# Latent attention: projections of all heads ahead of one stream of 32 block pairs

## The edit

All heads are projected before any attention, with two PSUM banks for each kind. The host lays the weights out anew: the rotary columns of two heads stand together on 128 partitions, once as they are and once with the halves swapped, so that one product with the cosines, one with the signed sines and a sum on GpSimd give the rotated queries of two heads; the key's columns are doubled, in two tiles that are zero for the other head's half. The position tables are made on 128 partitions. The 32 pairs of a long and a short block form one stream, the longest blocks first: scores, maxima and exponentials come in three chunks a pair, and the scores of pair j + 1 are issued between the turns and the products of pair j. The weights are not divided: V has a column of ones, the product's 129th column is the sum, and the output is multiplied by its reciprocal. The output then has queries on partitions, and eight of its blocks at a time are turned by TensorE into place.

```diff
-        pe.wait_ge(S["ml_qc"], n + 1)
+    for tb in range(4):
+        for h in range(4):
+            n = 4 * tb + h
+            if n >= 2:
+                pe.wait_ge(S["ml_qc"], n - 1)
+            mms(pe, k.bank(h % 2), [(a.wuq[:, kc, h * 128:(h + 1) * 128], a.c_qnT[:, kc, tbs])
+                                    for kc in range(2)]).then_inc(S["ml_q"], 1)
...
+            mms(pe, k.bank(2 + h % 2), [(a.wukv[:, kc, h * 256:h * 256 + 128], a.c_kvnT[:, kc, tbs])
+                                        for kc in range(2)]).then_inc(S["ml_kn"], 1)
...
+            mms(pe, k.bank(4 + h % 2), [(a.c_kvnT[:, kc, n * 128:(n + 1) * 128], vcol[:, kc])
+                                        for kc in range(2)]).then_inc(S["ml_v"], 1)
+            if h % 2 == 1:
...
+                for x in range(2):
+                    c0 = 512 + 256 * pr + 128 * x
+                    ins = mms(pe, k.bank(6 + x), [(a.wuq[:, kc, c0:c0 + 128], a.c_qnT[:, kc, tbs]) for kc in range(2)])
+def dve_rope(k, v, a, n, tbs):
+    v.tensor_tensor(out=a.A[n % 2], in0=k.bank(6), in1=a.cos[:, tbs], op=ALU.mult)
+    v.tensor_tensor(out=a.B[n % 2], in0=k.bank(7), in1=a.sin[:, tbs], op=ALU.mult).then_inc(k.S["ml_rt"], 1)
+def ml_blocks(j):
+    return 15 - j // 4, j // 4
+def pe_mla_scores(k, pe, a, j, c):
...
+    k0 = 1024 if c == 1 else 0
+    k1 = 1024 if c == 0 else (i + 1) * 128
+    col0 = 512 * ml_bank_s(j) if c == 2 else 0
+    if j >= 1:
+        pe.wait_ge(S["ml_p"], 3 * (j - 1) + c + 1)
...
+def pe_mla_pv(k, pe, a, j, r):
...
+    o = k.bank(7)[:, 256 * r:256 * r + 129]
+    mms(pe, o, [(PT[:, b, :], a.V[:, b, j % 4, 0:129]) for b in range(i + 1)]).then_inc(S["ml_o"], 1)
+def pe_mla_attn(k, pe, a):
...
+    for j in range(NPAIR):
+        pe_mla_turn(k, pe, a, j, 0)
+        if j % 4 == 0 and j >= 4:
+            pe_mla_out_turn(k, pe, a, j // 4 - 1, ml_t(j, 3))
+        if j + 1 < NPAIR:
+            pe_mla_scores(k, pe, a, j + 1, 0)
+            pe_mla_scores(k, pe, a, j + 1, 1)
+        pe_mla_turn(k, pe, a, j, 1)
+        pe_mla_pv(k, pe, a, j, 1)
+        pe_mla_turn(k, pe, a, j, 2)
+        if j + 1 < NPAIR:
+            pe_mla_scores(k, pe, a, j + 1, 2)
+        pe_mla_pv(k, pe, a, j, 0)
+def act_mla_attn(k, act, a):
...
+    for j in range(NPAIR):
...
+        act.copy(out=a.PTB[j % 2][:, 0:8, :],
+                 in_=k.bank_bf(5 + t % 2).rearrange("p (c t) -> p c t", t=128)).then_inc(S["ml_pta"], 1)
+        if j + 1 < NPAIR:
+            act_mla_exp(k, act, a, j + 1)
+def dve_mla_out(k, v, a, j, r):
...
+    v.reciprocal(out=a.rinv[r], in_=o[:, 128:129]).then_inc(V.sem, V.up())
     v.wait_ge(V.sem, V.n)
+    v.tensor_scalar(out=a.o[q % 2][:, r, h, :], in0=o[:, 0:128], scalar1=a.rinv[r][:, 0:1], scalar2=None,
+                    op0=ALU.mult).then_inc(S["ml_oc"], 1)
+def dve_mla_attn(k, v, a):
+    dve_mla_max_long(k, v, a, 0)
+    dve_mla_max_short(k, v, a, 0)
+    for j in range(NPAIR):
+        if j % 4 == 0 and j >= 4:
+            dve_mla_mix(k, v, a, j // 4 - 1, ml_t(j, 3))
+        if j + 1 < NPAIR:
+            dve_mla_max_long(k, v, a, j + 1)
+        dve_mla_turned(k, v, a, j, 1)
+        dve_mla_out(k, v, a, j, 1)
+        dve_mla_turned(k, v, a, j, 2)
+        if j + 1 < NPAIR:
+            dve_mla_max_short(k, v, a, j + 1)
+        dve_mla_out(k, v, a, j, 0)
+    dve_mla_mix(k, v, a, 7, 3 * NPAIR + 7)
```

More of the change, by code:

```diff
@@ L958, in __init__ @@
         M = k.M
+        m0 = M.top
+        tab = k.mixT[:, 0:4, :].rearrange("p h t -> p (h t)").bitcast(F32)
+        self.cos, self.sin = tab[:, 0:T], tab[:, T:2 * T]
+        self.krE = M.new("ml_krE", (T,), BF16)
+        self.krO = M.new("ml_krO", (T,), BF16)
+        self.negmask = M.new("ml_negmask", (128,), BF16)
+        self.pcoln = M.new("ml_pcoln", (2, 2), F32)
+        m1 = M.top
         self.c_qnT = M.new("ml_cq", (2, T), BF16)
         self.c_kvnT = M.new("ml_ckv", (2, T), BF16)
[L961 to L971, removed]
-        self.prow = M.new("ml_prow", (256,), F32, parts=2)
[L973 to L978, removed]
+        self.A = [M.new("ml_A%d" % j, (512,), F32) for j in range(2)]
+        self.B = [M.new("ml_B%d" % j, (512,), F32) for j in range(2)]
+        m2 = M.top
+        self.prow = M.new("ml_prow", (256,), F32, parts=2)
+        self.invf = M.new("ml_invf", (1,), F32)
+        self.sgn = M.new("ml_sgn", (1,), F32)
+        self.posi = M.new("ml_posi", (T,), I32)
+        self.ang = M.new("ml_ang", (T,), F32)
+        self.tf = M.new("ml_tf", (T,), F32)
+        self.ti = M.new("ml_ti", (T,), I32)
+        M.top = m2
         self.hT = M.new("ml_hT", (8, T), BF16)
-        self.w576 = M.new("ml_w576", (8, 576), BF16)
+        self.wlat = M.new("ml_wlat", (8, 768), BF16)
         self.sq = [M.new("ml_sq%d" % j, (512,), BF16) for j in range(4)]
@@ new lines, in __init__ @@
+        self.wuq = M.new("ml_wuq", (2, 1024), BF16)
+        self.wukv = M.new("ml_wukv", (2, 1024), BF16)
+        self.qn = M.new("ml_qn", (4, T), BF16)
+        self.kn = M.new("ml_kn", (4, T), BF16)
+        self.qr = M.new("ml_qr", (2, T), BF16)
+        self.V = M.new("ml_V", (16, 4, 132), BF16)
+        end = M.top
+        M.top = m1
+        self.PB = [M.new("ml_PB%d" % j, (T,), BF16) for j in range(2)]
+        self.PTB = [M.new("ml_PTB%d" % j, (16, 128), BF16) for j in range(2)]
+        self.Ps = [M.new("ml_Ps%d" % j, (1024,), BF16) for j in range(2)]
@@ new lines, in __init__, with sp_mla @@
+        assert M.top <= m2
+        M.top = end
+        self.PTs = [M.new("ml_PTs%d" % j, (8, 128), BF16) for j in range(2)]
+        self.o = [M.new("ml_o%d" % j, (2, 4, 128), BF16) for j in range(2)]
+        self.mx = [M.new("ml_mx%d" % j, (3,), F32) for j in range(2)]
+        self.nb = [M.new("ml_nb%d" % j, (2,), F32) for j in range(2)]
+        self.rinv = [M.new("ml_rinv%d" % j, (1,), F32) for j in range(2)]
+        M.top = m0
+def sp_mla(k, sp, a):
+    S = k.S
+    dr = k.dr
+    sp.dma_start(out=a.negmask, in_=dr["negmask_bf"]).then_inc(S["const"], 16)
+    sp.dma_start(out=a.invf, in_=dr["inv_freq"]).then_inc(S["ml_pos"], 16)
+    sp.dma_start(out=a.sgn, in_=dr["rope_sign"]).then_inc(S["ml_pos"], 16)
+    sp.dma_start(out=a.posi, in_=dr["positions"].partition_broadcast(128)).then_inc(S["ml_pos"], 16)
+    load_cols_sp(k, sp, a.prow, [dr["e_q_norm"][0:1, :], dr["e_kv_norm"][0:1, :]])
@@ new lines, in pool_mla @@
+        A, B = a.A[tb % 2], a.B[tb % 2]
+        g.tensor_tensor(out=a.krE[0:64, tbs], in0=A[0:64, :], in1=B[0:64, :], op=ALU.add)
+        g.tensor_tensor(out=a.krO[64:128, tbs], in0=A[64:128, :], in1=B[64:128, :], op=ALU.add).then_inc(S["ml_kr"], 1)
+    g.wait_ge(S["ml_x12"], 4)
+    g.dma_start(out=a.wuq, in_=dr["w_uql"].rearrange("(kc kp) n -> kp kc n", kp=128)).then_inc(S["ml_wu"], 16)
+    g.dma_start(out=a.wukv, in_=dr["e_w_ukv"][0].rearrange("(kc kp) n -> kp kc n", kp=128)).then_inc(S["ml_wu"], 16)
@@ L1076, in dve_mla_trig @@
+    g.wait_ge(S["ml_cn"], 16)
+    g.wait_ge(S["ml_kr"], 4)
+    g.memset(a.V[:, :, :, 128:129], 1.0).then_inc(S["ml_zero"], 1)
+    for tb in range(4):
+        tbs = slice(tb * 512, (tb + 1) * 512)
+        for pr in range(2):
+            n = 2 * tb + pr
+            g.wait_ge(S["ml_rt"], 4 + n + 1)
+            g.tensor_tensor(out=a.qr[:, pr, tbs], in0=a.A[n % 2], in1=a.B[n % 2], op=ALU.add).then_inc(S["ml_qr"], 1)
 def dve_mla_trig(k, v, a):
     S, V = k.S, k.own_dve
-    v.wait_ge(S["ml_pos"], 32)
+    v.wait_ge(S["ml_pos"], 48)
@@ L1125, in pe_mla_latents @@
         if tb >= 1:
[L1126 to L1129, removed]
+            pe.wait_ge(S["ml_rt"], tb)
+        for n in range(2):
+            ins = mms(pe, k.bank(6 + n), [(a.wlat[:, kc, 512 + 128 * n:640 + 128 * n], a.hT[:, kc, tbs])
+                                          for kc in range(8)])
+        ins.then_inc(S["ml_x12"], 1)
 def act_mla_latents(k, act, a):
@@ L1160, in dve_mla_latents, with pe_mla_proj @@
         v.wait_ge(S["ml_x12"], tb + 1)
[L1161 to L1168, removed]
+        if tb >= 2:
+            v.wait_ge(S["ml_kr"], tb - 1)
+        dve_rope(k, v, a, tb, tbs)
+def pe_mla_proj(k, pe, a):
+    S = k.S
+    pe.wait_ge(S["ml_wu"], 32)
+    pe.wait_ge(S["ml_cn"], 16)
+    pe.wait_ge(S["ml_rt"], 4)
+    for tb in range(4):
+        tbs = slice(tb * 512, (tb + 1) * 512)
+        for h in range(4):
[4 more added lines that the diff above has]
+                                    for kc in range(2)]).then_inc(S["ml_q"], 1)
+            if n >= 2:
+                pe.wait_ge(S["ml_knc"], n - 1)
+            mms(pe, k.bank(2 + h % 2), [(a.wukv[:, kc, h * 256:h * 256 + 128], a.c_kvnT[:, kc, tbs])
+                                        for kc in range(2)]).then_inc(S["ml_kn"], 1)
+            if n >= 2:
+                pe.wait_ge(S["ml_vc"], n - 1)
+            vcol = a.wukv.rearrange("p kc (h x) -> p kc h x", x=256)[:, :, :, 128:256]
+            mms(pe, k.bank(4 + h % 2), [(a.c_kvnT[:, kc, n * 128:(n + 1) * 128], vcol[:, kc])
```

(236 more changed lines are left out.)

255 lines of the change are left out of this document (36 added, 219 removed).

## The computation

```python
# per core: x (2048, 1024); 4 heads, nope 128, rope 64, v 128
c_q, c_kv, k_rope = sections of h @ w_in           # 256, 256, 64 columns
qf  = (rmsnorm(c_q, q_norm) @ w_uq).reshape(T, 4, 192)
kvf = (rmsnorm(c_kv, kv_norm) @ w_ukv).reshape(T, 4, 256)
q_nope, q_pe = qf[..., :128], qf[..., 128:]
k_nope, v    = kvf[..., :128], kvf[..., 128:]
# apply_rope: [x1*cos - x2*sin, x1*sin + x2*cos]; k_pe is shared by the heads
q_pe, k_pe = apply_rope(q_pe, cos, sin), apply_rope(k_rope, cos, sin)
for each block i of 128 queries, each head:
    s = (q_nope @ k_nope.T + q_pe @ k_pe.T) * 192 ** -0.5
    s = where(key_chunk <= query_chunk, s, -inf)   # chunks of 64 tokens
    o = softmax(s) @ v                             # keys 0 .. (i + 1) * 128
```

## Where the time went without the edit

| | us |
|---|---|
| three runs | 4228.82, 4016.19, 4188.95 (median 4188.95) |
| the profiled execution, its own time | 4012.23 |
| its span (slowest core) | 4011.2 |
| TensorE busy in the span | 2561.4 (64%) |
| VectorE busy | 1504.9 (38%) |
| ScalarE busy | 1261.7 (31%) |

### One profiled run, no edit

The page is one execution under the profiler, slowest core; times in us unless marked ns, Lnnn a source line. Parts: engine busy times, 40 slices in busy tenths (PEclk is TensorE's granted clock), DMA queues, the critical chain, the costliest instruction groups (busy, mean ns, idle before and its releaser), DMA issues.

```text
span 4011.2 us, 39017 instructions; the slowest of 8 cores (3991.6 to 4011.2 us)
## 1 busy us (share of the span) xinstructions
PE 2561.4 (64%) x13830; PEld 1373.1 (34%) x13830; DVE 1504.9 (38%) x2024; ACT 1261.7 (31%) x2193; POOL 419.2 (10%) x303
## 2 busy tenths in 40 slices
PE   1655555455544444465776998975545685789898
PEld 1222323323333333333442444432211344334343
DVE  4333333465544444423442113134663335311211
ACT  3222323344332323233332112135555333411211
POOL 0100000000000000031022111010001300411111
PEclk9866565677755565576877998977767786899899
DMA  3000000132200000015107605302101410462451
GB/s 105 10 0 1 1 0 1 9 29 27 26 1 1 1 1 1 1 27 90 22 1 106 79 1 80 47 6 29 24 0 26 84 27 1 69 85 31 95 74 42
DMA packets 171913, 126.09 MB, mean 31 GB/s; under 512 B 38046, under 2 KB 156832, under 8 KB 171692
## 3 DMA queue, kind: packets, MB, share of 16 engines
q0 software_dynamic: 162368, 94.40, 17.8%
q1 hardware_dynamic: 9356, 29.20, 2.4%
HBM read 209.58 MB, written 8.39 MB: 54 GB/s over the span
## 4 chain that ended last, share of the span: by engine, by line
PE 51%; DVE 19%; ACT 12%; issue 10%; DMA 6%; POOL 1%; SPq 1%; DVEq 0%; ACTq 0%; POOLq 0%
PE psum L88 42%; DMA ffn_wu<-ffn_w_in 2%; DVE mixT L1634 2%; DVE lru_xc L854 2%; DVE ml_mx L1337 1%; PE psum L1286 1%; ACT xa_P L511 1%; PE psum L192 1%; ACT gd_P L1824 1%; PE psum L1758 1%; DVE pre_hb L180 1%; PE psum L1262 1%; PE psum L1263 1%; PE psum L1746 1%; ACT ml_bigP L1310 1%
## 5 line engine op out<-in xcount | busy, mean ns | idle before, releaser
L88 PE MATMUL psum<-ffn_hT,ffn_wg 128*128 128x512 bf16 x1408 | 342.7, 387 | 35.4 <-DMA ffn_wu<-ffn_w_in 29.5
L88 PE MATMUL psum<-ffn_hT,ffn_wu 128*128 128x512 bf16 x1408 | 335.4, 381 | 0.0
L402 DVE TENSOR_TENSOR ffn_actT<-ffn_tmp,psum 128x512 bf16<-128x512 f32 x176 | 121.1, 688 | 544.0 <-PE psum L88 544.0
L88 PE MATMUL psum<-ffn_wout,ffn_actT 128*128 128x512 bf16 x1408 | 304.5, 379 | 4.2 <-DVE ffn_actT L402 4.2
L386 ACT ACTIVATE ffn_tmp<-psum 128x512 f32<-128x512 f32 x176 | 105.3, 598 | 521.8 <-PE psum L88 521.8
L192 PE MATMUL psum<-ident,pre_hb 128*128 128x128 bf16 x896 | 107.3, 295 | 198.4 <-DVE pre_hb L180 197.2
L88 PEld LDWEIGHTS psum<-ffn_hT,ffn_wg 128*128 128x128 bf16 x1408 | 139.2, 99 | 207.7 <-issue 47.2
L88 PEld LDWEIGHTS psum<-ffn_hT,ffn_wu 128*128 128x128 bf16 x1408 | 138.9, 99 | 170.0 <-issue 6.8
L88 PEld LDWEIGHTS psum<-ffn_wout,ffn_actT 128*128 128x128 bf16 x1408 | 137.4, 98 | 171.3 <-issue 6.1
L88 PE MATMUL psum<-lru_hT,lru_wy 128*128 128x512 bf16 x256 | 96.5, 559 | 114.6 <-ACT lru_A L819 114.6
L192 PEld LDWEIGHTS psum<-ident,pre_hb 128*128 128x128 bf16 x896 | 82.0, 132 | 224.5 <-issue 224.5
(11 more groups left out here) (328 smaller groups left out, 4715.6 us busy)
## 6 DMA issues: line engine op xcount, KB each, us to landing
ffn_wg<-ffn_w_in POOLq DMA_DIRECT2D x44, 512.0 KB, 6.1
ffn_wu<-ffn_w_in POOLq DMA_DIRECT2D x44, 512.0 KB, 8.0
ffn_wout<-ffn_w_out POOLq DMA_DIRECT2D x4, 2816.0 KB, 37.3
...
```

What stands on the lines that cost most here:

```text
L88: ins = pe.matmul(out, a, b, start=(i == 0), stop=(i == n - 1))
L402: v.tensor_tensor(out=f.actT[:, fc, tb * 512:(tb + 1) * 512], in0=f.sg[kk % 2], in1=k.bank(1 + (kk % 2) * 2), op=ALU.mult).then_inc(S["ffn ...
```

## Measured

The four timed runs of the changed kernel took 3823.56, 3718.16, 3710.82 and 3783.82 us, median 3750.99; a fifth execution on record took 3724.41. The mean span of the eight cores fell from 4002.9 to 3702.8 us, by 300.1 us.

A forecast was written before the change was run, and what follows sets the result against it. The prediction took chained latencies to bound the attention, its engines taking turns. From the profiled 4012 us it took 218 for attention and 83 for projections, added 5 at the start: 3716, given as 3720 us, range 3650 to 3890.

The forecast's parts named there:

- Attention, foreseen 256 us: First layer's latent attention: from 14.8 us a pair to 8, 256 us instead of 474, a saving near 218.
- The foreseen wait: In each attention pair, TensorE still waits about 1 us for the copies behind VectorE's maxima.
- VectorE's 5 us a pair: In the attention, a pair needs some 5 us of VectorE, beside 7.5 us of TensorE.
- Projections, foreseen 48 us: Projections of four heads in one double-buffered run: 48 us instead of about 131, saving 83.
- The 128 products: Projections: about 128 products of 512 columns, 0.43 us each at the low clock, 55 us; less at the high one.
- The start, foreseen +5 us: At the kernel's start, wider position tables may cost 5 us.
- The feared serialisation on single score buffers: Attention: the one stream serialises at 15 us a pair, ends add 10 us; about 3950 us, within 2%, chance 0.03.

## Afterwards

### Why the prediction was right

**The main cause.** The change saved about 300 us because work that took turns now overlaps. Of the attention's 206 us (472 to 266), issuing the next pair's scores, and taking their maxima, between the turns and products of the present pair is worth 109 to 129: with that order alone undone the attention took 395 us and the whole kernel 3846 instead of about 3718. Taking the division off the weights is worth 63 to 83 more: with the division alone put back the attention took 349 us. With both undone it took 458 in the one run made, so some 14 us belong to the rest of the rewrite. The projections gave 98 us (132 to 34).

**What bounds it.** The prediction read from the waits of the kernel before that chained latencies, and not a full engine, bound the attention. That held. Before, the busiest engine, TensorE, worked 51% of the attention's time, and the order alone, with no engine's work changed, was worth 109 to 129 us. With scores issued last, TensorE's turns wait 59 us for the exponentials, and these 255 us for the maxima; with the scores in between, the exponentials still wait 117 us, but the turns wait for nothing. The Trainium skill, in "Perfetto Trace Analysis", section Optimization Strategy, advises to find the gaps on the engine that one optimizes, to see which semaphore ends each of them, and to make that dependency start sooner or complete faster. These runs agree: starting the scores sooner was worth 109 to 129 us, and shortening the chain by the division 32 to 83.

**Attention, foreseen 256 us, measured 266.** The sum was nearly right, but of two terms that were both wrong and whose errors cancel, which is luck. TensorE was to be busy 7.5 us a pair, the figure at the old clock, and to wait 1 us for the copies behind VectorE's maxima, with the sum rounded down to 8 for a better clock. It was busy (22.88 + 148.61)/32 = 5.4 us and idle (266 - 171.5)/32 = 3.0. The busy term shrank because the granted clock, 0.57 to 0.60 before, stood at 0.88 from the fifth pair on; the direction of that had been foreseen, its size not. The foreseen wait was there and larger: 2.2 us in each pair ahead of the long block's product, nearly all for VectorE's copy of the turned weights. In one pair that was followed step by step, 1.1 of 2.06 us were the next pair's maximum and its scaling, taken ahead of the copy, and the copy itself took 0.68. VectorE's 5 us a pair were met: (15.84 + 142.41)/32 = 4.9.

**The clock rose with the overlap.** TensorE's granted clock moves between 1.2 and 2.4 GHz; its mean was 0.57 to 0.60 in the attention before, 0.61 with scores last, and, behind the first pairs, 0.74 with the division put back and 0.88 after the change. The Trainium skill, "TensorE: Matmul & The Clock Gate", section What's actually happening, says that the throttled state is the default and that activity releases it. These runs fit that as far as the clock rose where the order was denser; they do not show what decides it, for TensorE was busy 62% of the time at 0.61 and 64% at 0.88. The clock is a large part of how the order pays: with scores last TensorE is busy 74 us longer with the same products and idle 55 us longer. Of the whole 206 us, about 70 are busy time (241.0 to 171.5) and 136 are idle time (231.0 to 94.5). It is not all of it: with the clock low in both, 0.68 and 0.63, the second and third pair came 9.55 us apart after the change and 12.92 with scores last, and 2.4 of these 3.4 us are idle time.

**The division.** The prediction put its removal beside the overlap without a weight for either. Its worth hangs on the order around it: 32 us where it was left out of the kernel before, 63 us in the rewritten kernel with scores last, 83 us in the overlapped order. That it costs more there because it loads VectorE's queue was not shown apart from the clock, which also fell, from 0.88 to 0.74.

**Projections, foreseen 48 us, measured 34.** The 128 products were costed mostly at the low clock. They ran at 0.91, with TensorE busy 30.4 of 33.7 us. What made them long before was less the waits on single banks than the rotary work: with the old waits for the copies of keys and values put back they took 58 us, with the old amount of rotary work and the wait for its sum 82. That leaves 26 of the 98 us unexplained.

**The start, foreseen +5 us, measured +2.** The projections start at 165.3 us instead of 163; over the eight cores the start moved by 2.5 us on average. That the wider tables did it was not tested.

The terms, 218 + 83 - 5 = 296 us foreseen and 206 + 98 - 2 = 302 measured, differ by errors that nearly cancel: the saving was foreseen 12 us too large for the attention and 15 too small for the projections, and the loss at the start 3 too large. So the mechanism was right, and that the sum of 3716 us came within 3 us of the profiled 3718.16 is luck. The feared serialisation on single score buffers did not come: 8.3 us a pair, not 15.
